# Output projection with a third slot for mixed results, and a last stage that takes its tiles in another order, in a hybrid encoder layer on one core

### What is the reference?

```python
def run_layer(h, p_l, S0, h0, buf0, lb, lp):
    u = rmsnorm(h, lp['g_mix'])
    z = u @ lp['w_in']
    ...
    h = h + jnp.concatenate([oA, oB], axis=-1) @ lp['w_out']
    h = h + peer(rmsnorm(h, lp['g_ffn']), lp['w_peer_q'], lp['peer_keys'], lp['peer_u'], lp['peer_v'])
    h = h + (p_l @ lp['w_ple']) * jax.nn.sigmoid(rmsnorm(h, lp['g_ple']) @ lp['w_ple_gate'])
    return h, S_new, h_new, buf_new
...
y_prompt = rmsnorm(h_p, g_final)
y_sample = rmsnorm(h_s, g_final)
```

### What does the change do?

Output projection: the mixed results of the third tile (t = 2) get a slot of their own below the stage's other memory, are fetched ahead of the reload of the residual rows, and are converted right after the first two tiles. The fourth and fifth tiles' fetches, waits and conversions move accordingly. VectorE makes the weight remainders 3 and 5, GpSimd the other six. ScalarE makes the rounded part of block 5 ahead of the head's square root. The turn of tile 0 moves to the place of tile 1's, and tile 1's into the fourth tile (t = 3), after its second block.

Last stages: the embedding stage takes the tiles in the order 3, 6, 4, 7, 5, 8, 0, 1, 2. While the expert outputs of the last group are still summed, ScalarE squares the first three of these tiles and takes their root, and VectorE normalizes the first. The embedding stage begins with that tile's turn, then turns the embedding tokens, tiles 3 to 8 first, and its conversions on ScalarE and VectorE are in another order. The number of matmuls and of their columns is the same.

The diff, cut to its core:

```diff
+        BY_VECTOR = (3, 5)
...
+        third_at = LOW + 3 * T * 4
+        third = Space(P, "op3", third_at, MIDDLE)
+        chi3, clo3 = third("chi", [128, KC, 128], F32R), third("clo", [128, KC, 128], F32R)
+        c_raw3 = Space(P, "op3", third_at + D * 4, MIDDLE)("c_raw", [128, KC, 128])
         gain = Space(P, "op", WIN + D * 4, TOP)("gain", [128, D])
...
+        olo_v_done = s("olo_v")
+        w_in, c_in = [s(f"w_in{u}") for u in range(2)], [s(f"c_in{u}") for u in range(3)]
         o_in = [s(f"o_in{j}") for j in range(2, KC)]
         w_v = a["w_in"][0].rearrange("(k p) c -> p k c", p=128)
         w_o = a["w_out"][0].rearrange("(k p) c -> p k c", p=128)
+
+        def slot_of(t):
+
+            return t if t < 3 else (t - 3) % 2
+
+        def tile_parts(t):
+
+            u = slot_of(t)
+            return (chi3[:], clo3[:], c_raw3[:]) if u == 2 else (chi[:, u], clo[:, u], c_raw[:, u])
+
+        def following(t):
+
+            return {0: 3, 1: 4, 2: None}.get(t, t + 2 if t + 2 < NT else None)
 
         def load_weights(e, b):
...
                 def mixed(t):
-                    e.dma_start(c_raw[:, t % 2, 0:EARLY], cat_dram[:, :, t * 128:(t + 1) * 128]
-                                ).then_inc(c_in[t % 2], 16)
+                    e.dma_start(tile_parts(t)[2][:, 0:EARLY], cat_dram[:, :, t * 128:(t + 1) * 128]
+                                ).then_inc(c_in[slot_of(t)], 16)
 
                 def store_states(i):
...
                 for j in range(5, KC):
                     late_weights(j)
                 store_states(HA - 1)
+                e.wait_ge(gelu_y, HA)
+                e.wait_ge(dss_ready, HA)
+                mixed(2)
                 store_rg(HA - 1)
                 e.wait_ge(all_used, HA)
...
                             ).then_inc(gain2_in, 16)
-                for t in range(2, NT):
-                    e.wait_ge(o_summed, t - 1)
+                for t in range(3, NT):
+                    e.wait_ge(o_summed, t - 2 if t < 5 else t - 1)
                     mixed(t)
                 keys.load(e, 0, 0)
...
                 for j in range(KC):
-                    hi, lo = out_weights(j)
-                    rest = raw[:, j].rearrange("p k n -> p (k n)") if j < 2 else o_raw[:, j - 2]
-                    e.wait_ge(ohi_done, j + 1)
-                    nc.gpsimd.tensor_tensor(lo, rest, hi.bitcast(F32), ALU.subtract).then_inc(olo_done, 1)
+                    if j not in BY_VECTOR:
+                        hi, lo = out_weights(j)
+                        rest = raw[:, j].rearrange("p k n -> p (k n)") if j < 2 else o_raw[:, j - 2]
+                        e.wait_ge(ohi_done, j + 1)
+                        nc.gpsimd.tensor_tensor(lo, rest, hi.bitcast(F32), ALU.subtract).then_inc(olo_done, 1)
 
             @block.scalar
...
                 c_hi(1)
                 output_squares(HA - 1)
                 out_hi(4)
+                out_hi(5)
                 output_root(HA - 1)
-                for j in range(5, KC):
+                for j in range(6, KC):
                     out_hi(j)
                 last_hi(0)
                 last_hi(1)
+                c_hi(2)
+                last_hi(2)
                 e.wait_ge(st_out, HA * 2 * 16)
                 for t in range(NT):
-                    for before in {0: (), 1: (), 2: (0, 1)}.get(t, (t - 1,)):
+                    for before in {0: (), 1: (), 2: (0,), 3: (1, 2)}.get(t, (t - 1,)):
                         x2_hi(before)
                     squares2(t)
-                    if t + 2 < NT:
+                    if following(t):
                         e.wait_ge(o_summed, t + 1)
-                        c_hi(t + 2)
-                        last_hi(t + 2)
+                        c_hi(following(t))
+                        last_hi(following(t))
                     root2_of(t)
                 x2_hi(NT - 1)
...
+                def out_lo(j):
+                    hi, lo = out_weights(j)
+                    e.wait_ge(ohi_done, j + 1)
+                    v.tensor_tensor(lo, o_raw[:, j - 2], hi.bitcast(F32), ALU.subtract).then_inc(olo_v_done, 1)
+
...
                     state_chain(i)
                     if i == HA - 1:
                         c_lo(0)
+                        out_lo(3)
                         c_lo(1)
                     side_output(i)
+                    if i == HA - 1:
+                        out_lo(5)
                     output(i)
                 last_lo(0)
                 last_lo(1)
+                c_lo(2)
+                last_lo(2)
                 for t in range(NT):
-                    for before in {0: (), 1: (), 2: (0, 1)}.get(t, (t - 1,)):
+                    for before in {0: (), 1: (), 2: (0,), 3: (1, 2)}.get(t, (t - 1,)):
                         x2_lo(before)
                     add(t)
                     mean2_of(t)
-                    if t + 2 < NT:
-                        c_lo(t + 2)
-                        last_lo(t + 2)
+                    if following(t):
+                        c_lo(following(t))
+                        last_lo(following(t))
                     norm2(t)
                 keep_plain(0)
...
 
                 def out_product(t, j):
-                    e.wait_ge(olo_done, j + 1)
+                    if j in BY_VECTOR:
+                        e.wait_ge(olo_v_done, BY_VECTOR.index(j) + 1)
+                    else:
+                        e.wait_ge(olo_done, j + 1 - sum(x < j for x in BY_VECTOR))
                     e.wait_ge(*((clo_done, t + 1) if j < EARLY else (cat_lo, t + 1)))
...
                     e.wait_ge(added, t - 1)
                     for j in range(KC):
                         out_product(t, j)
-                        if t == 2 and j == 1:
-                            turn2(0)
+                        if t == 3 and j == 1:
+                            turn2(1)
                         if j == EARLY - 1:
-                            turn2(t - 1)
+                            turn2(0 if t == 2 else t - 1)
                 turn2(NT - 1)
...
-        assert tokens + gain + rows <= REGION
+        assert tokens + gain + rows + D + 2 * NT <= REGION
+        at = tokens + gain + rows
+        self.un = region[:, at:at + D]
+        self.stat, self.rstd = (region[:, at + D + x * NT:at + D + (x + 1) * NT] for x in range(2))
+        self.tiles = (*(GT + x + ND // 2 * y for x in range(ND // 2) for y in range(2)), *range(GT))
         self.ptok = region[:, 0:tokens].rearrange("p (t c) -> p t c", t=NT)
...
                             v_hi(g + 1, 1 - u, V_TILES[t])
 
                 in_pairs(e, first, body)
+                for x in range(3):
+                    if x % 2:
+                        e.wait_ge(added, (NG - 1) * ND + x + 3)
+                    else:
+                        e.wait_ge(held_added, x // 2 + 1)
+                    if x > 0:
+                        e.wait_ge(after.squared, x)
+                    nc.scalar.activation(held[:, SEQ[0]], P.h[:, after.tiles[x]], ACT.Square,
+                                         accum_out=after.stat[:, x:x + 1]).then_inc(after.squared, 1)
+                e.wait_ge(after.meaned, 1)
+                nc.scalar.activation(after.rstd[:, 0:3], after.stat[:, 0:3], ACT.Sqrt).then_inc(after.rooted, 1)
 
             @block.vector
...
                         gather(g, u, 2 * t + 1)
                         if last and t % 2 == 0:
                             add_held(t)
+                        if last and t == 3:
+                            e.wait_ge(after.squared, 3)
+                            v.tensor_scalar(after.stat[:, 0:3], after.stat[:, 0:3], 1.0 / D, EPS, ALU.mult, ALU.add
+                                            ).then_inc(after.meaned, 1)
+                        if last and t == 4:
+                            e.wait_ge(after.rooted, 1)
+                            v.reciprocal(after.rstd[:, 0:3], after.rstd[:, 0:3]).then_inc(after.rstd_ready, 1)
+                            e.wait_ge(after.rstd_ready, 1)
+                            e.wait_ge(after.gple_in, 16)
+                            v.scalar_tensor_tensor(out=after.un, in0=P.h[:, after.tiles[0]],
+                                                   scalar=after.rstd[:, 0:1], in1=after.gple,
+                                                   op0=ALU.mult, op1=ALU.mult).then_inc(after.normed, 1)
 
                 in_pairs(e, first, body)
...
-        un = sb("normed", [128, 2, D])
+        TILES, un = loads.tiles, (loads.un, sb("normed", [128, D])[:])
+        h_of = lambda t: P.h[:, TILES[t]]
...
                 w_hi(0)
+                x_hi(0)
+                p_hi(1)
+                p_hi(2)
                 w_hi(1)
-                for i in range(3):
-                    p_hi(i)
-                for t in range(3):
-                    squares(t)
-                root(0)
-                x_hi(0)
+                p_hi(0)
                 w_hi(2)
                 x_hi(1)
...
+                x_lo(0)
+                p_lo(1)
```

(90 more changed lines are left out.)

### Where does the old version spend its time?

The page is one execution under the profiler, slowest core; times in us unless marked ns, Lnnn a source line. Parts: engine busy times, 40 slices in busy tenths (PEclk is TensorE's granted clock), DMA queues, the critical chain, the costliest instruction groups (busy, mean ns, idle before and its releaser), DMA issues. The chain is left out here.

```text
span 3284.0 us, 50754 instructions
## 1 busy us (share of the span) xinstructions
PE 3123.7 (95%) x17340; PEld 2837.2 (86%) x17340; DVE 2660.4 (81%) x4846; ACT 1096.4 (33%) x1462; POOL 1088.5 (33%) x842
## 2 busy tenths in 40 slices
PE   7999988997889999999999999799999999999988
PEld 7999967997889999999999999688888888888877
DVE  5444443888889999999999987699999999999954
ACT  6545532111322222355555522222222222222142
POOL 1111110110165545544444454233343343334300
PEclk9999998999899999999999999899999999999999
DMA  4221131110599999999999998899999999999811
GB/s 118 61 62 50 45 132 37 44 36 15 190 338 284 292 283 292 287 330 323 326 320 327 323 348 316 321 363 353 359 347 360 345 356 351 365 341 366 313 46 58
DMA packets 405707, 806.59 MB, mean 246 GB/s; under 512 B 36192, under 2 KB 260080, under 8 KB 398192
## 3 DMA queue, kind: packets, MB, share of 16 engines
q0 software_dynamic: 110592, 402.70, 36.0%
q1 hardware_dynamic: 273136, 302.08, 28.0%
q10 hardware_dynamic: 21888, 100.67, 7.8%
HBM read 690.84 MB, written 114.50 MB: 245 GB/s over the span
## 5 line engine op out<-in xcount | busy, mean ns | idle before, releaser
L1436 POOL DMA_INDIRECT h<-in_peer_u,ga_rows x384 | 564.4, 1470 | 632.8 <-DVE ea_acc L1886 459.1
L157 PE MATMUL ea_pa<-x_rest_hi,ea_uhi 128*128 128x384 f32 x2048 | 699.3, 341 | 49.3 <-DVE ea_ulo L1751 46.9
L159 PE MATMUL ea_pa<-x_rest_hi,ea_ulo 128*128 128x384 f32 x2048 | 688.3, 336 | 0.0
L158 PE MATMUL ea_pa<-x_rest_lo,ea_uhi 128*128 128x384 f32 x2048 | 687.9, 336 | 0.0
L1436 POOL DMA_INDIRECT eo_ring<-in_peer_v,ga_rows x384 | 407.0, 1060 | 683.0 <-DVE h L2184 625.4
L2184 DVE SCALAR_TENSOR_TENSOR h<-eo_ring,eo_share,h 128x1024 f32<-128x1024 f32 x384 | 490.2, 1277 | 0.0
L1886 DVE CUSTOM_DVE_ANT_0 h<-h,x_plain 128x1024 f32<-128x1024 f32 x384 | 454.4, 1216 | 29.1 <-DMA h<-in_peer_u,ga_rows 29.1
L157 PEld LDWEIGHTS ea_pa<-x_rest_hi,ea_uhi 128*128 128x128 f32 x2048 | 387.1, 189 | 57.0 <-DVE ea_ulo L1751 26.1
L158 PEld LDWEIGHTS ea_pa<-x_rest_lo,ea_uhi 128*128 128x128 f32 x2048 | 387.6, 189 | 0.0
L159 PEld LDWEIGHTS ea_pa<-x_rest_hi,ea_ulo 128*128 128x128 f32 x2048 | 387.0, 189 | 0.0
L2120 ACT ACTIVATE eo_phi<-eo_prod 128x512 fp32r<-128x512 f32 x192 | 121.6, 634 | 785.8 <-DVE eo_prod L2158 721.0
(11 more groups left out here) (351 smaller groups left out, 5789.8 us busy)
## 6 DMA issues: line engine op xcount, KB each, us to landing
ea_raw<-in_peer_u SPq DMA_DIRECT2D x512, 128.0 KB, 6.7
x_region<-in_peer_v SPq DMA_DIRECT2D x128, 512.0 KB, 10.5
act_scratch<-ea_stage ACTq DMA_DIRECT2D x128, 384.0 KB, 5.8
w_scratch<-x_region ACTq DMA_DIRECT2D x24, 2048.0 KB, 9.7
x_region<-w_scratch SPq DMA_DIRECT2D x16, 1536.0 KB, 10.7
x_region<-act_scratch SPq DMA_DIRECT2D x16, 1536.0 KB, 14.9
eo_wt<-w_scratch SPq DMA_DIRECT2D x16, 1536.0 KB, 10.7
eo_at<-act_scratch SPq DMA_DIRECT2D x16, 1536.0 KB, 14.9
```

The source lines that it names most:

```text
L157: nc.tensor.matmul(out, w[0], x[0], start=first, stop=False)
L158: nc.tensor.matmul(out, w[0], x[1], start=False, stop=False)
L159: return nc.tensor.matmul(out, w[1], x[0], start=False, stop=last)
L1436: nc.gpsimd.indirect_dma_start(out=dst, out_offset=None, in_=table, in_offset=bass.IndirectOffsetOnAxis(ap=self.rows[:, m % GT, m // GT:m ...
```

### How long did it take before?

| | |
|---|---|
| time, median of 3 runs | 3284.73 us (3284.18 to 3285.16) |
| the profiled execution, its span | 3284.0 us |
| TensorE matmuls busy | 3123.7 us, 95% |
| VectorE busy | 2660.4 us, 81% |
| ScalarE busy | 1096.4 us, 33% |
| GpSimd busy | 1088.5 us, 33% |
| DMA | 806.59 MB, mean 246 GB/s |
| granted TensorE clock, 404 to 446 us | 0.96 |
| granted TensorE clock, 446 to 460 us | 0.63 |
| granted TensorE clock, 460 to 546 us | 0.99 |
| granted TensorE clock, 3120 to 3172 us | 0.90 |

### What did the forecast say?

TensorE was taken to set the time, so only its waits and the low clock behind them could be won: 10.2 - 3 + 3 = about 10 us, plus 5.5, gives 15.5 us, from 3284.7 to 3269 us, between 3263 and 3276 us.

### Faster or slower?

Run time went down by 0.53%.

| | before | after |
|---|---|---|
| time, median of 6 runs | 3284.94 us (3284.01 to 3295.55) | 3270.11 us (3268.17 to 3271.74) |
| ratio after / before | | 0.9947, 95% interval 0.9937 to 0.9957 |
| the profiled execution, its span | 3284.0 us | 3268.4 us |
| TensorE matmuls busy | 3123.7 us | 3120.0 us |

The kernel became 14.8 us (0.45%) faster by the medians. The ratio says 0.53%, as two of the six runs before are higher, 3288.25 and 3295.55 us. The prediction was 3269 us.

A forecast was written before the change was run, and what follows sets the result against it.

The forecast's parts named there:

- the last stage: Start of the last stage: 4 of TensorE's 7.5 us of waits go, and 1.5 us of half clock.
- the remainder of block 5: Output projection: remainder on VectorE removes most of 5.4 us of waits, but delays the head's output chain 1.2 us; counted 3 us.
- the third tile's two terms: Output projection: 7.7 us of wait and 2.5 us of half clock go; 3 us of new waits come.
- The new waits at the first two turns: Output projection: VectorE normalizes the first tile only behind the fourth tile's remainder, its data queued behind residual rows; 3 us.
- The fetch ahead of the residual rows: Output projection: with its own slot the third tile is fetched before the residual reload, so 7.7 and 2.5 us go.
- the forecast's half clock: Last stage: 1.5 us of half clock counted as won, beside 4 us of waits.
- The squares and the norm that moved into the expert outputs: Stage before the last: three squares fall in ScalarE's idle time, the added 1.3 us normalization in VectorE's, near its end.
- Both gains reach the end: Whole kernel: both gains, 10 and 5.5 us, pass to the end, since a barrier and TensorE's work follow.

### Why was the prediction right, and which of its steps were wrong?

The forecast was 15.5 us, from 3284.7 to 3269 us; the kernel became 14.8 us faster, 3270.1 us. Two causes of nearly the same size make it. TensorE no longer stands before the third tile of the output projection: with that part alone (a third slot, its early fetch, the moved turns) the kernel took 3278.4 us beside 3285.8 us, 7.4 us less. And it stands less at the start of the last stage: the last stages' part alone gave 6.8 us. The output projection's whole part gave 9.3 us; what is left of it, 1.9 us, fits the order in which ScalarE rounds the weights. That the sum came within 1 us or so is partly luck, as errors of its terms cancelled: the remainder of block 5 was forecast 1 to 1.5 us too large, the last stage 1.3 us too small, and the third tile's two terms each about 2 us too large, with opposite signs.

**The third tile (forecast: 10.2 us of wait and half clock go, 3 us of new waits come, so 7.2 us).** The net was right, 7.4 us. Both terms were too large. The 10.2 us came from one traced execution; another trace of the same output projection had 6.1 us of wait and 2.0 us of half clock (12 matmuls in 4.8 us, against 2.8 us at the full clock), so 8.1 us. The new waits at the first two turns were 0.5 and 0.7 us, not 3 us. The forecast laid them to the queue: the fourth tile's results still come behind the residual rows, and VectorE normalizes the first tile only behind that tile's remainder. It does so (the remainder, then the normalization, in the kernel after):

```profile
447.56 0.96 DVE L980 TENSOR_TENSOR op_clo<-op_c_raw,op_chi 128x768 fp32r<-128x768 f32 x1 [5.54 <-ACT op_chi L591]
...
448.96 1.67 DVE L1008 SCALAR_TENSOR_TENSOR op_un_first<-h,ffn_rstd,op_gain 128x256 f32<-128x256 f32 x4
```

But TensorE meanwhile has six blocks of the third tile to multiply, 8.4 us, and arrives only half a microsecond too early.

**The fetch ahead of the residual rows.** The forecast took this as what makes the slot useful, and it is. With the fetch put behind the nine residual tiles the kernel took 3277.0 us; the data came at 445.2 us, VectorE idled 14.0 us for it and held up the first tile's add, and the third tile began at 448.55 us instead of 441.81 us. What was left of the output projection's gain was 2.3 us. Of the 6.7 us later start, 5.2 us are the late data and its conversion, and 1.5 us the add that VectorE makes only behind them. A free buffer brought next to nothing here while the transfer into it stood in a queue behind 4.7 MB.

**The remainder of block 5 (forecast: VectorE's help removes 3 us).** This step was wrong in its cause and too large. With all remainders back on GpSimd the kernel took 3270.6 us, the same as the change within its spread, and TensorE went from the last turn of the heads' rows to the turn behind block 5 in 11.4 us, against 11.6 us with VectorE's help. The forecast charged VectorE 1.2 us for its remainder; it took 3.19 us, and the turn then waited 1.5 us for VectorE. What counts is ScalarE's order. Before, it made block 5's rounded part only behind the head's square root, for which it waited for VectorE; the part was ready at 425.9 us:

```profile
424.75 0.21 ACT L696 ACTIVATE mx_rs<-mx_rs 128x9 f32<-128x9 f32 x1 [4.23 <-DVE mx_rs L933]
424.87 2.93 ACT L563 ACTIVATE op_whi<-op_w_raw 128x1024 fp32r<-128x1024 f32 x3
```

With that one line moved, and nothing else, the stretch between the two turns took 11.3 us, beside 12.8 and 13.0 us in two traces of the old order. That is 1.5 us; the times give 1.9 us, with an interval that reaches zero.

In the trace of before the stretch took 15.5 us, from 415.56 to 431.08 us. Of the 2.7 us beyond 12.8 us, 1.2 us are the lower clock behind its wait of 4.83 us: block 5's six matmuls took 2.7 us (the rows below), and 1.5 us in the trace of the same output projection that has 12.8 us.

```profile
428.39 0.77 PE L157 MATMUL pm_ps<-op_whi,op_chi 128*128 128x512 f32 x1 [4.83 <-POOL op_wlo L529]
...
431.08 1.53 PE L1148 MATMUL pm_ps<-ident,mx_kdtok 128*128 128x128 f32 x9
```

The other 1.5 us come from a collision, which made the head's square root come 9.2 us after the start of the stretch instead of 7.7 us. VectorE's product for the side output took 3.54 us, beside GpSimd's remainder; alone it takes 1.34 us. The two rows of the kernel before, VectorE's and GpSimd's:

```profile
419.52 3.54 DVE L923 TENSOR_TENSOR op_cat<-mx_xc,h 128x1152 f32<-128x1152 f32 x1
```

```profile
419.30 2.54 POOL L529 TENSOR_TENSOR op_wlo<-op_w_raw,op_whi 128x1024 fp32r<-128x1024 f32 x1 [0.52 <-ACT op_whi L563]
```

GpSimd began first and ended at 421.84 us, and VectorE ended 1.2 us later, at 423.06 us. In the kernel after, the remainder that was moved to VectorE meets GpSimd in the same way and takes 3.19 us:

```profile
418.93 1.34 DVE L950 TENSOR_TENSOR op_cat<-mx_xc,h 128x1152 f32<-128x1152 f32 x1
...
420.40 3.19 DVE L974 TENSOR_TENSOR op_wlo<-op_w_raw,op_whi 128x1024 fp32r<-128x1024 f32 x1
```

```profile
419.32 3.19 POOL L552 TENSOR_TENSOR op_wlo<-op_w_raw,op_whi 128x1024 fp32r<-128x1024 f32 x1 [2.26 <-ACT op_whi L586]
```

Here VectorE's product began first, at 418.93 us, and ran undisturbed, and GpSimd's remainder took 3.19 us, where one beside an idle VectorE took 2.36 us (at 408.86 us); then VectorE's remainder waited in its turn. The Trainium skill, "SBUF — State Buffer", section "SBUF: two separate sides", calls the port pair of VectorE and GpSimd "an exclusive lock, not a bandwidth split", held from start to end by whichever began first, also between a VectorE operation with two SBUF inputs and a GpSimd operation that reads SBUF; these rows agree. The Trainium skill, "Perfetto Trace Analysis", section "Optimizing Scalar/DVE Operations", says that moving work between the two engines might therefore not help; the 11.4 and 11.6 us agree with that too.

**The last stage (forecast: 4 us of waits and 1.5 us of half clock).** Right, with a size that was a little small. TensorE's three waits at its start fell from 7.5 to 3.4 us, and the trace's last stage is 6.0 us shorter in all, so 1.9 us are from other terms. The granted clock there, from 3120 to 3172 us, is 0.97 instead of 0.90, which fits the forecast's half clock, but no run takes it apart from the rest. The part alone gave 6.8 us by the times. Which of its edits bring this (the early squares and normalization, the order of the conversions, the order of the tiles) was not separated. The squares and the norm that moved into the expert outputs cost nothing that can be seen: the stretch that holds them (11000th to 16600th matmul) took 1230.1 us after and 1230.7 us before, between 1227.9 and 1231.1 us in all eight traces.

**Both gains reach the end.** They do, and add up: 9.3 and 6.8 us apart, 14.8 us together, within the spread of the runs. The two traces by themselves mislead here. They show 12.7 us gained in the output projection and 4.1 us lost in the early expert activations, which the change doesn't touch. But seven traces of changed kernels, one of them with the output projection of before, have 70.7 to 73.6 us in that stretch, and only the trace of before 68.3 us; and the same trace had the longest output projection. Since the kernel with only the last stages changed shows the longer stretch as well, it is no effect of the output projection's change. That it is chance in when gathered rows land is the likeliest reading (VectorE waited 7.4 us for them in the trace of before, and 9.3 to 12.5 us in the seven others, one of them of a kernel that differs from it in one line); a second trace of the unchanged kernel was not taken.

### What carries over to other kernels?

When an engine waits for a tile's data, ask for two things at once: a buffer that is free early, and a place in the transfer queue ahead of the bulk that nobody needs yet. Before moving work from GpSimd to VectorE, look at who made its input and when: here the order on a third engine gave what there was to gain, and the two engines held each other up. A wait read from one trace is one draw; where a second trace of the same code exists, the sum should use both.

### What did the runs show of the hardware?

- A product of VectorE with both inputs in SBUF (128x1152) took 1.34 us alone and 3.54 us when GpSimd's subtraction had begun 0.2 us before it; with VectorE first, it took 1.34 us and GpSimd's 3.19 us instead of 2.36 us. In three traces with the same order of work up to there, GpSimd began 0.2 us before VectorE in one and 0.2 and 0.3 us after it in the two others; the stretch around it took 15.5 us in the first and 13.0 and 12.8 us in the others, of which 1.5 us are the collision and 1.2 us the lower clock behind a longer wait.
- The lower clock follows TensorE's waits: after the 7.7 us wait the first matmul of the third tile ran at half clock (0.77 us), after the 6.2 us wait of the late fetch too (0.79 us), after the 4.8 us wait before block 5 too (0.77 us), and in the kernel after, with waits of 1.5 us at most there, the granted clock from 446 to 460 us was 1.00 instead of 0.63. Near waits of 2 us it could go either way: with 1.7 and 2.0 us of waits before two blocks the granted clock from 422 to 433 us was 0.84 in the kernel with the slot alone, with 1.9 and 2.0 us 1.00 in the one with only the last stages changed.
